# The memory's values with tokens as rows: which operand of a matmul stands still

## What was changed

For the values the operands change places. A block of 128 tokens of the memory is stationary, and 512 columns of the weights move; a unit now holds two blocks of 128 weight rows by 512 columns (the same 512 KB), four units make one half of the value's columns, and two PSUM tiles, one for each 128 tokens, gather through those four. The result has tokens on the partitions and goes straight to `mn`, scaled by a factor per partition. That factor is made by two one-column matmuls of the sum of squares, next to the sum's own. The transposes and `mv0`, `mv1` are gone; `mv` is stored from `mn`; two waits on that store go, and one is moved. The keys stay as they were.

```diff
+    def token_rows(self, evict, name, **what):
+        groups = [self.new_tile() for _ in range(MEM // P)]
+        for j in range(CH // 2):
+            self.split_no.append(len(self.split_units))
+            self.split_units.append(len(self.units))
+            self.units.append((name + (j,), 0, CH))
+            s = self.add("lin", src="mem", tiles=[("s", P * t, P * t + P) for t in range(MEM // P)], groups=groups, evict=evict,
+                         unit=len(self.units) - 1, k0=2 * j, nk=2, total=CH, last=j == CH // 2 - 1, **what)
...
     def memory(l, splits, part):
         for n in part:
-            kv, m = divmod(n, CH)
-            sc.lin("mem", mem_tiles, "memory", ("ca_kv", l, kv, m), [(s + 1, 0) for s in splits] if n == 0 else None,
-                   kv=kv, n=m, l=l)
-            turn_due()
-            if kv and m % 2:
-                due.append(dict(what="mem", n=m // 2, l=l, need=sc.tiles))
-        if part[-1] == 2 * CH - 1:
-            turn_due()
+            sc.lin("mem", mem_tiles, "memory", ("ca_k", l, n), [(s + 1, 0) for s in splits] if n == 0 else None, n=n, l=l)
+
+    def memory_values(l):
+        for f in range(2):
+            sc.token_rows("memory_v", ("ca_v", l, f), n=f, l=l)
...
-    memory(0, mem_splits, range(4, 2 * CH))
+    memory(0, mem_splits, range(4, CH))
+    memory_values(0)
...
+            def token_rows(s):
+                slot = sc.split_no[s.unit] % RING
+                pe.wait_ge(sem["unit_lo"], sc.split_no[s.unit] + 1)
+                for (_, a, b), group in zip(s.tiles, s.groups):
+                    if s.k0 == 0:
+                        tile_free(group)
+                    hi, lo = source(s)["s"]
+                    for k in range(s.nk):
+                        kk, c = s.k0 + k, slice(512 * k, 512 * k + 512)
+                        for i, (x, w) in enumerate(((hi, "w_hi"), (lo, "w_hi"), (hi, "w_lo"))):
+                            mm = pe.matmul(bank(group.bank), x[:, kk, a:b], buf[w][:, slot, c], start=(kk == 0 and i == 0),
+                                           stop=(kk == s.total - 1 and i == 2))
+                    mm.then_inc(sem["tile_done"], 1)
...
+                    if s.name in ("mem0", "mem1"):
+                        for t in range(MEM // P):
+                            pe.matmul(bank(SUM_BANKS[0])[:, MEM + t:MEM + t + 1], buf["ssum_mem"][:, P * t:P * t + P], buf["ones"][:, 0:1],
+                                      start=True, stop=True)
+                        pe.matmul(bank(SUM_BANKS[0], P, MEM), buf["ones"][:], buf["ssum_mem"][:, :], start=True, stop=True
+                                  ).then_inc(sem["tile_done"], 1)
+                        continue
...
-                    act.wait_ge(stored["mv"], 16 * (1 + s.l))
...
-                elif s.evict == "ca_q" and s.l == 0 and s.n == 0:
-                    dve.wait_ge(stored["mv"], 16)
                 elif s.evict == "gate" and s.i == 0:
-                    dve.wait_ge(stored["mv"], 32)
+                    dve.wait_ge(stored["mk"], 16 * (1 + s.l))
+                    dve.wait_ge(stored["mv"], 16 * (1 + s.l))
...
+                    if s.evict == "memory_v":
+                        t = a // P
+                        dve.tensor_scalar(buf[f"mn{s.l}"][:, t, 512 * s.n:512 * s.n + 512], bank(group.bank), buf["rs_mem"][:, MEM + t:MEM + t + 1],
+                                          None, ALU.mult).then_inc(sem["freed"], 1)
```

More of the change, by code:

```diff
@@ L113, in __init__ @@
     def __init__(self, kind, norms, splits=(), src=None, tiles=None, groups=None, evict=None, unit=None, k0=0, nk=0, total=0,
-                 last=True, ready=None, c=None, n=None, l=None, i=None, g=None, kv=None, into=None, silu=None, t=None, job=None, jobs=None,
+                 last=True, ready=None, c=None, n=None, l=None, i=None, g=None, into=None, silu=None, t=None, job=None, jobs=None,
                  by_chunk=False, put_off=False, late=None, pt=None, draw=0, mixes=0, turns=0, what=None, need=None, name=None, done=None, added=0, group=None):
@@ L118, in __init__ @@
         self.total, self.last, self.ready, self.c, self.n, self.l, self.i, self.g = total, last, ready, c, n, l, i, g
-        self.kv, self.into, self.silu, self.t, self.job, self.pt = kv, into, silu, t, job, pt
+        self.into, self.silu, self.t, self.job, self.pt = into, silu, t, job, pt
         self.jobs = jobs
@@ L188, in lin @@
         s.splits = [self.new_split() for _ in range(splits)]
+        return s
+    def token_rows(self, evict, name, **what):
[6 more added lines that the diff above has]
+                         unit=len(self.units) - 1, k0=2 * j, nk=2, total=CH, last=j == CH // 2 - 1, **what)
+            for t, group in enumerate(groups):
+                group.done = self.done + t + 1
+            self.done += len(groups)
+            self.unit_done.append(self.done)
         return s
@@ L324, in schedule @@
     mem_tiles = [("s", 0, MEM)]
[L326 to L331, removed]
     def residual(stage, l, source, ready, into, chunks=(CH,), hf=0, then=None):
@@ L467, in schedule @@
     splits = residual("even_out", 0, "g", ready, "ca0", then=lambda: mem_splits.extend(memory_in(0)))
-    sc.norm("mem0", [(0, MEM)], mem_splits[-1])
+    sc.norm("mem0", [(0, MEM + 2)], mem_splits[-1])
     memory(0, mem_splits, range(4))
     sc.norm("ca0", tiles_of(SLOTS), splits[-1])
-    memory(0, mem_splits, range(4, 2 * CH))
+    memory(0, mem_splits, range(4, CH))
+    memory_values(0)
     ready = ca(0, splits)
@@ L474, in schedule @@
     splits = residual("ca_o", 0, "g", ready, "ffn0", then=lambda: mem_splits.extend(memory_in(1)))
-    sc.norm("mem1", [(0, MEM)], mem_splits[-1])
+    sc.norm("mem1", [(0, MEM + 2)], mem_splits[-1])
     memory(1, mem_splits, range(2))
     sc.norm("ffn0", tiles_of(SLOTS), splits[-1])
-    memory(1, mem_splits, range(2, 2 * CH))
+    memory(1, mem_splits, range(2, CH))
+    memory_values(1)
     splits = ffn(0, splits, "mix1")
@@ L609, in buffers @@
             ("sq_mem", [P, 2, MEM], F32, "out0", "caout0"),
-            ("rs_mem", [P, MEM], F32, "out0", "caout0"), ("ssum_mem", [P, MEM], F32, "out0", "caout0"),
+            ("rs_mem", [P, MEM + 2], F32, "out0", "caout0"), ("ssum_mem", [P, MEM], F32, "out0", "caout0"),
             ("rs_q", [P, QUERIES], F32, "mix1", "final")]
     out += [("mem0", [P, CH, MEM], F32, "out0", "out0")] + both("m0", [P, CH, MEM], "out0", "out0")
-    out += [("mk0", [P, CH, MEM], F32, "out0", "cross0"), ("mv0", [P, CH, MEM], F32, "out0", "out0"),
+    out += [("mk0", [P, CH, MEM], F32, "out0", "cross0"),
             ("mn0", [P, 2, D], F32, "out0", "cross0")]
@@ L617, in buffers @@
     out += [("mem1", [P, CH, MEM], F32, "caout0", "caout0")] + both("m1", [P, CH, MEM], "caout0", "caout0")
-    out += [("mk1", [P, CH, MEM], F32, "caout0", "cross1"), ("mv1", [P, CH, MEM], F32, "caout0", "caout0"),
+    out += [("mk1", [P, CH, MEM], F32, "caout0", "cross1"),
             ("mn1", [P, 2, D], F32, "caout0", "cross1")]
@@ L844, in value_turns @@
                 return [(buf["v1"][:, s.c % 2, o:o + w], w, P * i) for i, (o, w) in enumerate(pick)]
-            if s.what == "uc":
-                return [(block_of(buf["uc"][:, s.n % 2, :], g), min(P, DENSE - P * g), P * g) for g in range(4)]
-            return [(buf[f"mv{s.l}"][:, 2 * s.n + c, P * m:P * m + P], P, P * (2 * m + c)) for m in range(2) for c in range(2)]
+            return [(block_of(buf["uc"][:, s.n % 2, :], g), min(P, DENSE - P * g), P * g) for g in range(4)]
         def turned_place(s, i, rows):
@@ L854, in turned_place @@
                 return buf["v_nat1"][0:rows, s.c % 2, 4 * s.n + i, :]
-            if s.what == "uc":
-                return buf["u_tok"][0:rows, i, P * s.n:P * s.n + P]
-            return buf[f"mn{s.l}"][:, i // 2, P * (2 * s.n + i % 2):P * (2 * s.n + i % 2) + P]
+            return buf["u_tok"][0:rows, i, P * s.n:P * s.n + P]
         def sample_mix(s):
@@ L952, in linear @@
                     return
+                if s.evict == "memory_v":
+                    token_rows(s)
+                    return
                 for t, ((part, a, b), group) in enumerate(zip(s.tiles, s.groups)):
@@ L1274, in linear @@
                     act.dma_start(dram[f"dil_{s.evict[0]}"][s.c], buf[s.evict][:, s.c % 2, :]).then_inc(stored[f"{s.evict[0]}{s.c % 2}"], 16)
-                elif s.evict == "memory" and s.n == CH - 1:
+                elif (s.evict == "memory" and s.n == CH - 1) or (s.evict == "memory_v" and s.n == 1):
                     act.wait_ge(sem["freed"], done)
-                    name = "mv" if s.kv else "mk"
-                    act.dma_start(dram[name][s.l], buf[f"{name}{s.l}"][:, :, :]).then_inc(stored[name], 16)
+                    name, from_ = ("mk", "mk") if s.evict == "memory" else ("mv", "mn")
+                    act.dma_start(dram[name][s.l], buf[f"{from_}{s.l}"][:, :, :]).then_inc(stored[name], 16)
```

(21 more changed lines are left out.)

## The program it belongs to

```python
D_MODEL, MEM_LEN, CA_HEADS, CA_HEAD_DIM = 1024, 256, 4, 256

def memory_kv(mem, g, w_kv):                       # mem (1, 256, 1024), w_kv (1024, 2048)
    bn, m, _ = mem.shape
    mk, mv = jnp.split(rms_norm(mem, g) @ w_kv, 2, axis=-1)
    return mk.reshape(bn, m, CA_HEADS, CA_HEAD_DIM), mv.reshape(bn, m, CA_HEADS, CA_HEAD_DIM)

def cross_attn(h, mk, mv, w_q, w_o):
    bn, L, _ = h.shape
    q = (h @ w_q).reshape(bn, L, CA_HEADS, CA_HEAD_DIM)
    o, _ = attend(q, mk, mv, jnp.ones((L, mk.shape[1]), dtype=bool))
    return o.reshape(bn, L, -1) @ w_o
```

## Baseline

| | before |
|---|---|
| time, median of 3 runs | 1446.32 us (1420.8 to 1515.5) |
| profiled execution, time | 1419.46 us |
| profiled execution, span | 1417.6 us |
| TensorE busy | 1353.6 us (95%), 9662 matmuls |
| weight loads busy | 1294.9 us (91%) |
| VectorE, ScalarE, GpSimd busy | 497.6, 435.4, 376.3 us |
| chain that ended last | PE 78%, DVE 5%, ACT 2% |
| granted clock over the eight cores | 0.977 to 0.983 |

### One profiled run, no edit

The page is one execution under the profiler, slowest core; times in us unless marked ns, Lnnn a source line. Parts: engine busy times, 40 slices in busy tenths (PEclk is TensorE's granted clock), DMA queues, the critical chain, the costliest instruction groups (busy, mean ns, idle before and its releaser), DMA issues.

```text
span 1417.6 us, 23659 instructions; the slowest of 8 cores (1414.3 to 1417.6 us)
## 1 busy us (share of the span) xinstructions
PE 1353.6 (95%) x9662; PEld 1294.9 (91%) x9662; DVE 497.6 (35%) x1329; ACT 435.4 (31%) x900; POOL 376.3 (27%) x172
## 2 busy tenths in 40 slices
PE   5999988999999999999999999999999999999997
PEld 4899977999998899999999999999998778799997
DVE  6656356252244362222211122222344523322211
ACT  7333333353333354322211222223333212221100
POOL 1222211347311338433333333334322100000000
PEclk9999998899999999999999999999999989899999
DMA  6311213226510227422222322222452136277762
GB/s 213 115 43 48 61 31 100 81 71 208 192 46 31 75 75 214 143 75 77 78 68 77 104 75 78 78 62 77 120 186 103 59 123 226 80 214 218 216 209 91
DMA packets 45448, 157.32 MB, mean 111 GB/s; under 512 B 5688, under 2 KB 9152, under 8 KB 43933
## 3 DMA queue, kind: packets, MB, share of 16 engines
q1 hardware_dynamic: 39100, 134.62, 31.3%
q10 hardware_dynamic: 6241, 21.20, 4.6%
HBM read 147.78 MB, written 8.05 MB: 110 GB/s over the span
## 4 chain that ended last, share of the span: by engine, by line
PE 78%; DVE 5%; ACT 2%; issue 1%; POOL 1%; DVEq 0%; ACTq 0%
PE psum L980 69%; PE psum L1054 1%; PE psum L1098 1%; PE psum L1076 1%; PE psum L1037 1%; PE psum L1113 1%; PE psum L1065 1%; POOL w_lo L923 1%; PE psum L1164 1%; DVE p_att L1663 1%; PE psum L1149 0%; PE psum L1174 0%; DVE m_lo L1426 0%; DVE g_lo L1762 0%; DVE ssum_mem L1423 0%
## 5 line engine op out<-in xcount | busy, mean ns | idle before, releaser
L923 POOL TENSOR_TENSOR w_lo<-w_raw,w_hi 128x1024 fp32r<-128x1024 f32 (+1 forms) x162 | 375.5, 2321 | 736.4 <-ACT w_hi L1186 736.2
L980 PE MATMUL psum<-h_hi,w_hi 128*128 128x298 f32 (+3 forms) x1248 | 382.1, 306 | 2.7 <-DVE rs L1775 1.9
L980 PE MATMUL psum<-h_hi,w_lo 128*128 128x298 f32 (+3 forms) x1248 | 378.3, 303 | 0.0
L980 PE MATMUL psum<-h_lo,w_hi 128*128 128x298 f32 (+3 forms) x1248 | 378.0, 303 | 0.0
L980 PEld LDWEIGHTS psum<-h_hi,w_hi 128*128 128x128 f32 x1248 | 236.4, 189 | 4.3 <-DVE rs L1775 2.2
L980 PEld LDWEIGHTS psum<-h_lo,w_hi 128*128 128x128 f32 x1248 | 236.5, 190 | 0.7
L980 PEld LDWEIGHTS psum<-h_hi,w_lo 128*128 128x128 f32 x1248 | 236.5, 190 | 0.5
L1186 ACT ACTIVATE w_hi<-w_raw 128x1024 fp32r<-128x1024 f32 (+1 forms) x162 | 161.5, 999 | 158.3 <-PE psum L980 131.9
L980 PE MATMUL psum<-hq,w_wide 128*128 128x178 f32 x832 | 127.3, 314 | 0.0
L980 PEld LDWEIGHTS psum<-hq,w_wide 128*128 128x128 f32 x832 | 126.0, 189 | 1.2 <-issue 1.2
L980 PE MATMUL psum<-hid_lo,w_hi 128*128 128x298 f32 x352 | 106.1, 302 | 0.0
(11 more groups left out here) (261 smaller groups left out, 2001.6 us busy)
## 6 DMA issues: line engine op xcount, KB each, us to landing
w_raw<-in_w SPq DMA_DIRECT2D x153, 512.0 KB, 3.8
w_wide<-in_w SPq DMA_DIRECT2D x81, 512.0 KB, 4.7
xin<-in_x SPq DMA_DIRECT2D x8, 582.0 KB, 13.1
w_raw<-in_w SPq DMA_DIRECT2D x16, 192.0 KB, 2.4
w_wide<-in_w SPq DMA_DIRECT2D x8, 384.0 KB, 4.2
x<-in_x ACTq DMA_DIRECT2D x1, 2384.0 KB, 14.3
mem<-in_mem ACTq DMA_DIRECT2D x2, 1024.0 KB, 6.0
out_mk<-mk ACTq DMA_DIRECT2D x2, 1024.0 KB, 6.7
```

The source lines that it names most:

```text
L923: pool.tensor_tensor(buf["w_lo"][:, i % RING, 0:w], buf["w_raw"][:, n % RAW, 0:w], buf["w_hi"][:, i % RING, 0:w].bitcast(F32), ALU.subtrac ...
L980: mm = pe.matmul(out, block_, x[:, kk, a:b], start=(kk == 0 and i == 0), stop=(kk == s.total - 1 and i == len(terms) - 1))
```

## Forecast, written ahead of the run

TensorE was taken to bound the memory's values, with GpSimd close behind. Gain 2 x (0.5 width + 2.6 turns and last wait) - 1 for one-column matmuls = 5 us, from 1419.46 us: predicted 1415 us, range 1406 to 1442.

## Measured

The kernel now needs 0.64% less time.

| | before | after |
|---|---|---|
| time, median of 22 runs each | 1433.29 us (1420.46 to 1564.01) | 1415.7 us (1412.51 to 1549.31) |
| ratio after / before, 95% interval | | 0.9936 [0.9908, 0.9964] |
| profiled execution: time, span | 1419.46, 1417.6 us | 1415.52, 1413.7 us |
| spans of its eight cores, median | 1416.35 us | 1408.7 us |
| TensorE busy, matmuls | 1353.6 us, 9662 | 1348.8 us, 9446 |

The ratio says 0.64% faster, with an interval that is 5 to 13 us of the 1420.46.

What follows compares the result with a forecast made beforehand.

Steps and rivals of the forecast that it cites:

- Turns: Memory's values: three transpose turns inside the stage, 0.44 us each on TensorE's chain, go; with the end 2.6 us a layer.
- the last wait: End of the values: the last turn, with its wait for the eviction, holds TensorE 1.26 us a layer, which goes.
- The width of the matmuls: Memory's values: a 512-column matmul every 0.23 us against 0.238 for two halves, about 0.5 us gained a layer.
- The path to slower: Values: 512-column matmuls not overlapping, 394 ns each, cost 30 us more, 1450 us; slower by over 2% had chance 0.05.
- The four one-column matmuls: Memory's per-token norm: four added fp32 matmuls, 378 ns each of two parts, overlapped, cost about 1 us in all.
- A little may come back as waits: Values: weight units last 2.8 us instead of about 3.0; GpSimd's split barely fits, so some waits may return, unsized.
- The low start: Whole kernel: the forecast counted from the profiled execution's 1419.46 us, because the times before spread widely.
- the small gain: Whole kernel: the terms for both layers, less the one-column matmuls, sum to 5 us gained.

## Afterwards

### Why the prediction held, and where its steps were off

The kernel became 0.64% faster, 0.9936 [0.9908, 0.9964], and the median, 1415.7 us, lies beside the forecast 1415; that it lies so close is in part luck, as shown below. The main cause is that the transposes left TensorE's in-order path. With the tokens as rows but the matmuls still 256 columns wide, the values of one layer took 22.8 us where they had taken 25.3: 2.5 us a layer.

- **Turns (the four transposes after every second unit of values) and the last wait: forecast 2.6 us a layer, measured 2.5.** Three turns of 0.44 us and one end of 1.26 us were read from the chain, not from the 276 ns that a list of groups shows for one transpose. Four transposes overlap, so 4 x 276 ns would have been 1.1 us a turn.
- **The width of the matmuls, 512 columns in place of 256: forecast 0.5 us a layer, measured 22.8 - 22.3 = 0.5.** 96 matmuls of 512 columns took 22.30 us, 0.232 us each, where two of 256 took 0.237. The columns stay the same in number, and what is saved is 0.005 us for each pair. The Trainium skill, "TensorE: Matmul & The Clock Gate", section "Wait — 56ns, not 53.3ns?", states N ÷ 2.4 GHz plus about 2.5 ns from start to start, for back-to-back matmuls: 216 ns at 512 columns and, by an estimate from that figure, 109 ns at 256. This kernel's fp32r matmuls took 232 and 119 ns, and the measurement decides.
- **The path to slower, 512-column matmuls that do not overlap:** each lasts 394 ns, the duration that the forecast had drawn out from 368 ns at 452 columns, but they start 0.232 us apart. The 30 us that this path priced were never there.
- **The four one-column matmuls (two in each layer), forecast as 1 us of cost: this step failed.** They take 0.45 us of TensorE a layer and cost nothing. They run ahead of a wait of TensorE for GpSimd's split whose end other engines set, 5.55 us from the last residual to that split before and after. So the wait shrank by about what they take, from 1.98 to 1.47 us in layer 0 and from 0.96 to 0.46 us in layer 1.
- **The clock was not in the sum.** Behind the wait of 1.98 us among the keys of layer 0 TensorE's granted clock dropped to its lower level, 0.213 us for 256 columns, on five of eight cores, which cost those cores 1.5 us (27.7 against 26.2 us for the keys of layer 0). Behind 1.47 us it held on all eight. With the one-column matmuls alone added to the kernel before, it held on all eight; taken out of the kernel after, it fell on three of eight. The Trainium skill, "TensorE: Matmul & The Clock Gate", section "What's actually happening", says that throttled is the default and that activity releases it. The trace agrees as far as it goes: the fall came behind an idle stretch, of 1.98 us.
- **"A little may come back as waits": it did, and it was not sized.** The values take a median of 23.35 and 23.06 us where 22.30 is the floor, so 1.0 and 0.8 us are given back. The limit was not GpSimd's split by itself, as the forecast had it, but the weights' DMA: the 1 MB store of the keys runs beside it. With that store moved behind the values they took 22.30 to 22.32 us on every core.
- **The waits on the store that the change removed** were free: with them put back VectorE stood 7.5 us and the kernel kept its gain, 0.9911 [0.9862, 0.9961].

So misses cancelled. The sum charged 1 us for the one-column matmuls, which were free, and nothing for late weights or for the clock. From the first of the memory's sums to the end of its values, both layers together, the eight cores became 5.5 us shorter in the mean, where the sum had 5: 6.0 us for turns, last wait and width, less 1.8 us of late weights where the kernel before had already lost 0.4, plus 0.9 us of clock, 1.5 us on five of eight. The forecast also counted from 1419.46 us, quicker than each of the 22 runs before (lowest 1420.46), and its gain of 5 us is at the lower end of the measured 5 to 13 us. The low start made the forecast too low, the small gain made it too high, and the two nearly cancelled.

The means of the runs below 1425 us, nine before and sixteen after, are 6.5 us apart. The last 1 us of it is not explained by the memory, and part of what scatters there is the same clock, at waits that the change does not touch. At the end of layer 0's cross attention, with waits of 1.0 to 1.1, 0.6 and 1.7 us within 9 us, it fell on five cores before and on three after, and the way from the memory of layer 0 to that of layer 1 took them some 161 us in place of 159.5. In layer 1's attention, behind a wait of 1.90 us, it fell on four cores after and on none before: 24 matmuls of 452 columns took 6.67 us there in place of 5.11. The kernel after there, on core 5, where it fell, and on core 4, where it held (last but two: the granted clock):

```profile
1092.00:1098.00 6.00, 5.75 (x21) 5.16 (x21) 0.19 (x3) 1.28 (x2) 4.43 (x2) 0.72 0.71 252
...
1088.00:1094.00 6.00, 5.97 (x44) 5.23 (x44) 0.66 (x2) 1.06 (x1) 4.67 (x2) 1.00 0.71 249
```

Core 5, the slowest of the profile after, has both of these falls. Besides, the cores reach the memory between 306.4 and 309.2 us before and between 305.6 and 310.2 us after, a scatter that single executions do not settle. Whether the change has a part in these falls, and whether there is a further gain elsewhere, stays open.

### What to carry to other kernels

Price a transpose by what the chain of waits gains when it goes, in-order waits included, and a wider matmul by the pitch, not by the duration in a list. Before charging an added instruction, look for a wait behind it whose end other engines set: there it can be free, and here it saved the clock as well. When a change makes a stretch shorter, look at once at what feeds it and at the stores that run beside the feed.

### What was not expected of the hardware

TensorE's granted clock falls behind a short wait on some cores and holds on others of the same execution: at the memory's keys on 13 of 24 cores behind 1.98 us and on none of 36 behind 1.46 to 1.54 us, at 1.5 us a fall. The length of one wait is not all that decides: on three cores before it fell where waits of 1.07 and 0.60 us stand 1.3 us apart. And a 1 MB store on the same DMA engines was enough to make a stream of 512 KB every 2.8 us late, by up to 1.5 us of waiting TensorE on a core; with the store moved behind the values no core waited there.
